# A decoder layer with a mixture of experts: a new SBUF layout, an earlier first weight tile, a ninth tile, 4 MB up tiles, and two biases moved

**Trace summary.** One profiled execution on the slowest core, in us unless ns is written; L12 is line 12 of the kernel. 1 busy time (PEld: TensorE's weight loads), 2 busy tenths in 40 slices (PEclk: granted clock), 3 DMA queues, 4 the chain that ended last, 5 costly groups with the idle time before them and its releaser, 6 DMA issues.

```text
span 1203.4 us, 13199 instructions
## 1 busy us (share of the span) xinstructions
PE 1146.7 (95%) x5377; PEld 534.3 (44%) x5377; DVE 404.5 (34%) x668; ACT 226.2 (19%) x350; POOL 32.0 (3%) x41
## 2 busy tenths in 40 slices
PE   9999999999999999999998999999989999998998
PEld 7788788883333333333333333333333333333332
DVE  4765556863223222322222222222222222222221
ACT  3545547431000000101100000000000000000001
POOL 0001232000000000000000000000000000000000
PEclk9999999999998999999999999999999999999999
DMA  9754655599999999999999999999999999999996
GB/s 351 251 182 148 209 168 162 175 411 429 427 426 423 413 426 426 428 430 427 428 426 428 428 429 428 427 428 428 429 429 427 427 428 427 428 429 426 429 427 255
DMA packets 52322, 454.87 MB, mean 378 GB/s; under 512 B 4368, under 2 KB 4528, under 8 KB 27504
## 3 DMA queue, kind: packets, MB, share of 16 engines
q1 hardware_dynamic: 50816, 449.69, 90.2%
q0 software_dynamic: 784, 2.38, 0.6%
q10 hardware_dynamic: 672, 2.03, 0.5%
HBM read 453.04 MB, written 1.05 MB: 377 GB/s over the span
## 4 chain that ended last, share of the span: by engine, by line
PE 55%; DMA 39%; DVE 2%; issue 1%; ACT 1%; SPq 0%; DVEq 0%
PE PS L1500 19%; DMA prob_raw<-in_w_mlp 16%; DMA merge_raw<-in_w_mlp 12%; DMA raw<-in_w_mlp 12%; PE PS L1506 10%; PE PS L1303 5%; PE PS L1305 5%; PE PS L1304 5%; PE PS L1536 3%; PE PS L1475 2%; PE PS L1320 1%; PE PS L1482 1%; PE PS L1488 1%; PE PS L1527 1%; PE PS L1490 1%
## 5 line engine op out<-in xcount | busy, mean ns | idle before, releaser
L1500 PE MATMUL PS<-raw,XG 128*64 128x512 f32 x544 | 123.2, 595 | 11.2 <-DMA raw<-in_w_mlp 11.2
L1208 DVE TENSOR_SCALAR hT<-PS 128x512 f32<-128x512 f32 x32 | 22.1, 692 | 318.0 <-PE PS L1500 318.0
L806 ACT ACTIVATE hT<-hT 128x512 f32<-128x512 f32 x31 | 19.5, 630 | 553.3 <-DVE hT L1208 553.3
L1500 PE MATMUL PS<-merge_raw,XG 128*64 128x512 f32 x480 | 107.3, 596 | 5.4 <-DMA merge_raw<-in_w_mlp 5.0
L884 DVE TENSOR_TENSOR rest<-raw,mix_hi 128x2048 fp32r<-128x2048 f32 x38 | 86.9, 2290 | 48.6 <-ACT mix_hi L652 48.4
L1139 DVE COPY XG<-PS 128x512 f32<-128x512 f32 x32 | 22.1, 692 | 229.3 <-PE PS L1482 229.3
L1146 DVE TENSOR_TENSOR X<-X,PS 128x512 f32<-128x512 f32 x120 | 74.4, 681 | 53.2 <-PE PS L1536 53.2
L1303 PE MATMUL PS<-mix_hi,hTh 128*128 128x512 f32 x224 | 89.0, 397 | 0.6 <-DVE rest L884 0.5
L1305 PE MATMUL PS<-mix_hi,hTl 128*128 128x512 f32 x224 | 88.6, 396 | 0.0
L1304 PE MATMUL PS<-rest,hTh 128*128 128x512 f32 x224 | 88.2, 394 | 0.0
L652 ACT ACTIVATE mix_hi<-raw 128x2048 fp32r<-128x2048 f32 x38 | 72.6, 1914 | 42.6 <-PE PS L1305 39.6
(11 more groups left out here) (267 smaller groups left out, 1254.7 us busy)
## 6 DMA issues: line engine op xcount, KB each, us to landing
raw<-in_w_mlp SPq DMA_DIRECT2D x48, 2048.0 KB, 34.0
merge_raw<-in_w_mlp SPq DMA_DIRECT2D x47, 2048.0 KB, 32.5
gate_raw<-in_w_mlp SPq DMA_DIRECT2D x24, 2048.0 KB, 31.8
value_raw<-in_w_mlp SPq DMA_DIRECT2D x24, 2048.0 KB, 32.4
hi_raw<-in_w_mlp SPq DMA_DIRECT2D x24, 2048.0 KB, 32.5
prob_raw<-in_w_mlp SPq DMA_DIRECT2D x24, 2048.0 KB, 33.9
raw<-in_w_in SPq DMA_DIRECT2D x24, 1024.0 KB, 5.2
raw<-in_w_mem_kv SPq DMA_DIRECT2D x4, 1024.0 KB, 5.1
```

Source lines behind the costliest of these rows:

```text
L1208: dve.tensor_scalar(glu, PS[:, 0:1024:2], LIMIT, None, ALU.min).then_inc(swi, 1)
L1500: mm = pe.matmul(PS[h * SL:(h + 1) * SL, n * 512:(n + 1) * 512], XG[:, 2 * u + c, :], tile[:, cols], start=False, stop=(u == W1U - 1 and c ...
```

**Old kernel.**

| | before |
|---|---|
| time, median of 3 (lowest to highest) | 1206.01 us (1205.09 to 1206.44) |
| the profiled execution | 1205.45 us, span 1203.4 us |
| TensorE (PE) busy | 1146.7 us, 95% |
| VectorE, ScalarE, GpSimd busy | 404.5, 226.2, 32.0 us |
| moved by DMA, mean rate | 454.87 MB, 378 GB/s |
| chain that ended last | PE 55%, DMA 39% |

**Task.**

```python
x = x + y @ w_out                                    # end of the mixer
xt = rms_norm(x, g_ffn)
top_v, top_e = lax.top_k(xt @ w_router + b_router, 4)
wts = softmax(top_v)
# for each expert e, its tokens:
hdn = xblk @ w_mlp1[e] + b_mlp1[e]                   # 1024 -> 2048, f32
act = min(glu, 7) * sigmoid(1.702 * glu) * (clip(lin) + 1)
y += wts * (act @ w_mlp2[e] + b_mlp2[e])             # 1024 -> 1024, f32
```

**Modification.** The loads get a new order at the start: the tile of slot 7 is asked for when the branch ret1 is done (before the last mixer unit), then slots 2, 0, 1, 3, 4, 5, 6. The second down tile of item 0 (load 9) gets a place of its own outside the ring, in three pieces of other tensors, and is used once. From item 4 on, two up tiles are loaded by one 4 MB transfer into two neighbouring slots, when both are free; the rows of a partition are then four neighbouring rows of w_mlp1 and not two. For that the layout in SBUF is rearranged (not shown). The four late tasks of the down bias are left out; each is now one more product in a scatter of items 2 to 5. The bias of w_mlp1 is fetched earlier, and its second part is made on GpSimd and not on VectorE. The columns of the token transposes follow the new order of rows.

```diff
+SINGLE_ITEMS = 4
+FIRST_ORDER = (7, 2, 0, 1, 3, 4, 5, 6)
+EXTRA = ("down", 0, 1)
 LAST_BANK = {(0, 0): 4, (0, 1): 3, (1, 0): 7, (1, 1): 5}
 SLOT = {load: n % SLOTS_N for n, load in enumerate(LOADS)}
-USE = {load: n // SLOTS_N for n, load in enumerate(LOADS)}
+
+
+def in_pairs(load):
+    return load[0] == "up" and load[1] >= SINGLE_ITEMS
+
+
+LANDED_AT, LANDED, loaded = {}, {}, [0] * SLOTS_N
+for _load in LOADS:
+    LANDED_AT[_load] = SLOT[_load] - _load[2] % 2 * in_pairs(_load)
+    loaded[SLOT[_load]] += not (_load == EXTRA or in_pairs(_load) and _load[2] % 2)
+    LANDED[_load] = loaded[LANDED_AT[_load]]
...
-LATE = [("cnt",), ("off",), ("tabT",), ("tab",)] + [("b2", t, n) for t in range(TT) for n in range(2)]
+LATE = [("cnt",), ("off",), ("tabT",), ("tab",)]
+B2_ITEM = 2
...
+            def load_w1_half(e, u, tile, landed):
+                rows = w1[e, 512 * (u // 2):512 * (u // 2) + 512, :].rearrange("(p k) n -> p k n", k=4)
+                sp.dma_start(tile.rearrange("p (k n) -> p k n", k=2), rows[:, 2 * (u % 2):2 * (u % 2) + 2, :]).then_inc(landed, 16)
+
+            def load_w1_pair(e, u, pair, landed):
+                sp.dma_start(pair[:, :], w1[e, 256 * u:256 * u + 512, :].rearrange("e (p k) n -> p (e k n)", k=4)).then_inc(landed, 16)
+
+            def load_w2(e, v, tile, landed):
+                sp.dma_start(tile, w2[e, 4 * v * P:(4 * v + 4) * P, :].rearrange("e (p k) n -> p (e k n)", k=4)).then_inc(landed, 16)
+
+            def first_round(slot):
+                if slot == 7:
+                    sp.wait_ge(unit_used, UNITS_DONE[GI["br_ret1"]])
+                elif slot == 2:
+                    sp.wait_ge(unit_used, UNITS_DONE[GI["br_mem1"]])
+                    sp.wait_ge(silu_done, 2)
+                elif slot == 0:
+                    sp.wait_ge(y_done, 4)
+                elif slot == 1:
+                    sp.wait_ge(b1l, 1)
+                elif slot == 3:
+                    sp.wait_ge(unit_used, max(m for m in SPLIT_UNITS if HI_SLOT[SPLIT_UNITS.index(m)] == MIX_HL) + 1)
+                elif slot == 4:
+                    sp.wait_ge(unit_used, N_MIX - 2)
+                else:
+                    sp.wait_ge(unit_used, N_MIX)
+                kind, j, u = LOADS[slot]
+                load_w1_half(j, u, ring[slot], ring_in[slot])
...
+                if m == N_MIX - 1:
+                    first_round(FIRST_ORDER[0])
+                if m == UNITS_DONE[GI["gate0"]]:
+                    for half in range(2):
+                        sp.dma_start(b1raw[32 * half:32 * half + 32, :], a["b_mlp1"][0]).then_inc(b1_in, 16)
...
+            for slot in FIRST_ORDER[1:]:
+                first_round(slot)
+            rows = w2[EXTRA[1], 4 * EXTRA[2] * P:4 * (EXTRA[2] + 1) * P, :].rearrange("(p k) n -> p k n", k=4)
+            sp.wait_ge(lg_parts, 1)
+            sp.dma_start(mT_rows.rearrange("p (k n) -> p k n", k=2), rows[:, 1:3, :]).then_inc(extra_in, 16)
+            sp.wait_ge(xt_done, 2 * TT)
+            sp.dma_start(extra[3], rows[:, 3, :]).then_inc(extra_in, 16)
+            sp.wait_ge(sq_done, sum(SQUARES))
+            sp.dma_start(extra[0], rows[:, 0, :]).then_inc(extra_in, 16)
...
+            for n, load in enumerate(LOADS[:-IU]):
+                kind, j, u = load
+                if n < SLOTS_N or load == EXTRA or in_pairs(load) and u % 2:
+                    continue
+                slot_used(n - SLOTS_N + in_pairs(load))
                 tile, landed, _ = weight_tile(kind, j, u)
-                if kind == "up":
-                    load_w1(slice(j, j + 1), u, tile, landed)
+                if in_pairs(load):
+                    load_w1_pair(slice(j, j + 1), u, pairs[SLOT[load] // 2], landed)
+                elif kind == "up":
+                    load_w1_half(j, u, tile, landed)
...
+                for u in (0, 2):
+                    sp.wait_ge(up_used, W1U * (j - 1) + u + 2)
+                    _, landed, _ = weight_tile("up", j, u)
+                    load_w1_pair(e, u, pairs[SLOT["up", LOOPED, u] // 2], landed)
...
+            pool.wait_ge(task_done, TASKS[("pv",) + out_block(NH - 1)] + 1)
             pool.memset(b1s[64:P, :].bitcast(F32), 0.0).then_inc(zeroed, 1)
+            pool.wait_ge(b1h, 1)
+            pool.tensor_tensor(b1s[32:64, :], b1raw[32:64, :], b1s[32:64, :].bitcast(F32), ALU.subtract).then_inc(b1l, 1)
...
+                rows = [tile[:, c * D:(c + 1) * D] for c in range(4)]
+                if isinstance(j, int) and ("down", j, v) == EXTRA:
+                    rows, landed, count = extra, extra_in, 16 * 3
...
+                        with_b2 = isinstance(i, int) and i - B2_ITEM == 2 * t + n
+                        if with_b2:
+                            pe.wait_ge(b2_in, 32)
+                            pe.matmul(scatter_bank(t, n), tabT[:, 1, t * P:(t + 1) * P], b2s[:, n * 512:n * 512 + 512], start=True, stop=False)
+                        pe.matmul(scatter_bank(t, n), ST[rows, t * P:(t + 1) * P], Y[rows, :], start=not with_b2, stop=True).then_inc(sc_pe, 1)
```

More of the change, by code:

```diff
@@ L75 @@
 SLOTS_N = 8
+SINGLE_ITEMS = 4
+FIRST_ORDER = (7, 2, 0, 1, 3, 4, 5, 6)
+EXTRA = ("down", 0, 1)
 LAST_BANK = {(0, 0): 4, (0, 1): 3, (1, 0): 7, (1, 1): 5}
 SLOT = {load: n % SLOTS_N for n, load in enumerate(LOADS)}
-USE = {load: n // SLOTS_N for n, load in enumerate(LOADS)}
+def in_pairs(load):
[5 more added lines that the diff above has]
+    LANDED[_load] = loaded[LANDED_AT[_load]]
 LAST_DOWN = [(len(LOADS) + v) % SLOTS_N for v in range(W2U)]
 assert not set(LAST_DOWN) & {SLOT[load] for load in LOADS[-IU:]}
+assert all(SLOT[load] % 2 == load[2] % 2 for load in LOADS) and LOADS[SLOTS_N + 1] == EXTRA
 Q_GROUPS = ["rqk", "mq", "mk", "cq", "ck"]
@@ L219, in build @@
         first.close()
[L220 to L226, removed]
+        raw_tile = sb("raw", [P, 8192])
+        raw = [raw_tile[:, 2048 * i:2048 * i + 2048] for i in range(MIX_RING)]
         first = ExitStack()
@@ L230, in build @@
         hT = sb("hT", [P, KC, S])
+        heads = ExitStack()
+        mix_hi = [sb(f"mix_hi{i}", [P, 2048], F32R, scope=heads) for i in range(MIX_HL)]
+        mix = ExitStack()
+        qTs = {g: sb(f"qT_{g}", [P, 4, S], scope=mix) for g in ("rqk", "mq", "mk")}
+        bg = sb("bg", [P, 2, 512], scope=mix)
+        qTs.update({g: sb(f"qT_{g}", [P, 4, S], scope=mix) for g in ("cq", "ck")})
+        mix.close()
+        mix = ExitStack()
+        oT_homes = {(br, p): sb(f"oT_{br}{p}", [P, 4, S], F32R, scope=mix)
+                    for br, p in (("moba", 0), ("ret", 0), ("unused", 0), ("ret", 1), ("mem", 0), ("mem", 1))}
@@ new lines, in build @@
+        mem = sb("mem", [P, TT, D], scope=mix)
+        V = {g: sb(f"V_{g}", [P, TT, 512], scope=mix) for g in ("rv", "cv", "mv", "rg")}
+        gates = sb("gates", [P, TT, 3 * D], scope=mix)
+        tq = [sb(f"tq{i}", [P, TT, 512], scope=mix) for i in range(2)]
+        PTs = sb("PTs", [P, 2048], scope=mix)
+        hTl = sb("hTl", [P, KC, S], F32R, scope=mix)
+        PT = [PTs[:, i * 512:(i + 1) * 512] for i in range(4)]
+        o_ret = sb("o_ret", [P, TT, 512], scope=mix)
+        b2_rows = sb("b2_rows", [P, D], scope=mix)
@@ new lines, in build @@
+        oT_homes["moba", 1] = sb("oT_moba1", [P, 4, S], F32R, scope=mix)
+        oTp = {br: [oT_homes[br, p] for p in range(2)] for br in ("moba", "ret", "mem")}
+        alibi = sb("alibi", [P, 384], scope=mix)
+        mix.close()
+        heads.close()
+        head_tile = sb("head_raw", [P, 8192])
+        first = ExitStack()
+        sb("branch_values", [P, 4096 + 2048], scope=first)
+        mix_hi.append(sb(f"mix_hi{MIX_HL}", [P, 2048], F32R, scope=first))
+        first.close()
+        value_tile = sb("value_raw", [P, 8192])
@@ new lines, in build @@
+        first = ExitStack()
+        sb("gates_kept", [P, 6144], scope=first)
+        b1raw = sb("b1raw", [P, 2048], scope=first)[0:64, :]
+        first.close()
+        gate_tile = sb("gate_raw", [P, 8192])
+        b1s = sb("b1s", [P, FF2], F32R)
+        XG = sb("XG", [P, KC, SL])
+        AT = sb("AT", [P, KC, SL])
+        Y = sb("Y", [P, 512])
+        R = sb("R", [P, 512])
+        SG = sb("SG", [P, TT, SL])
+        SS = sb("SS", [P, TT, 2 * SL])
+        ST = sb("ST", [P, S])
+        BL = sb("BL", [P, 4, SL], F32R)
@@ L231, in build @@
+        ends = sb("ends", [P, 128 + D + D + 384])
+        b2s = ends[0:NE, 128:128 + D]
+        SS2 = ends[:, 0:256].rearrange("p (t s) -> p t s", t=TT)
+        STL = ends[:, 256:768]
+        AT2 = ends[:, 768:1280].rearrange("p (k s) -> p k s", s=SL)
+        Y2 = ends[:, 1280:1792]
+        X = sb("X", [P, TT, D])
         first = ExitStack()
@@ L278, in build @@
         items = sb("items", [1, MAX_ITEMS + 2], I32)
[L280 to L299, removed]
         probs = [hx[:, i // 2, (i % 2) * 512:(i % 2) * 512 + 512] for i in range(4)]
@@ L311, in build @@
         warm_tile = tq[1][:, 0, 0:P]
[L312 to L337, removed]
```

(66 more changed lines are left out.)

**Predicted.** The prediction took the expert stage to be bound by its weight stream. Start -1, gaps -1.5, end +3 and rate -2 summed to -1.5 us, so 1204.5 us, range 1200 to 1209.

**After the run.** The kernel needs nearly the same time, 0.41% less.

The changed kernel takes 1201.12 us (median of 6 runs, 1198.76 to 1202.89) against 1206.22 us before (6 runs). The ratio is 0.9959 with a 95% interval of 0.9946 to 0.9972: 5.1 us faster, between 3.4 and 6.5 us. The profiled execution took 1201.06 us, span 1199.3 us. TensorE (PE) is busy for 1148.5 us and GpSimd for 37.0 us, the mean DMA rate is 379 GB/s, and the chain that ended last is now 67% PE and 27% DMA.

The account below looks back on a forecast made before the run.

Parts of the forecast that it names:

- TensorE frees the slots no sooner: Start of the weight stream: TensorE was taken to free the ring's slots at unchanged times, limiting the earlier load's gain.
- The head start: Start of the stream: first load about 6 us earlier plus a ninth tile, counted as 1 us of gain, not 4.9.
- way to slower: Strongest slower case: rate stays 428 GB/s, pairs drain the queue near item 4, tail loses 3 us: 1209 us; slower 0.20.
- The fall of the stream around item 3: Stream gaps at item 3's late tasks, 422 and 412 GB/s: without the four bias tasks all 1.5 us come back.
- The end: Last item: with pairs the third up tile must wait until the fourth has landed, some 3 us of loss.
- The rate: Weight stream: fewer transfers per item and longer runs, allowed 0 to 4 us of gain, 2 us in the likeliest case.
- The likeliest of the stated outcomes: Whole kernel time within 0.2% of before, chance 0.43, against 0.37 for faster and 0.20 for slower.

**Why the prediction was right in its direction and too small.**

**The main cause.** The kernel is 5.1 us faster, and the largest part comes from the rearranged layout in SBUF. With the layout alone (and with it the up bias on GpSimd, another order of the first loads, and the new split of the up rows, which the mixer doesn't read) it takes 1202.64 us against 1206.08 us, 3.4 us less (1.9 to 4.3 us by its interval). Putting the up bias back on VectorE in the changed kernel leaves it at 1201.25 us, level with 1201.12 us, so it isn't that. With the new layout the back-to-back products of the mixer follow each other every 227 ns and not every 231 ns, and the stretch from 75 us to the first expert product takes 200.7 us and not 203.3 us, 2.5 us less (the rest of the 3.4 us is within the interval). The weight stream follows the slots that the mixer and the first item free, so it starts that much sooner and keeps the lead. Which tensor's place does it was not tried; in the trace of the kernel before, the products of the same kind of weight tiles with mTh and mTl already come every 227 ns, and only those with hTh, hTl or a branch's output are slower, so the place of these is the likely cause.

**The step that failed: "TensorE frees the slots no sooner".** The forecast took the layout for a matter of where loads may go, and the mixer's pace for fixed, so it put at nothing what was worth about 3.4 us. Item 0 started at 275.65 us and not at 277.48 us in the profiled executions, and load 12 went out at 298.69 us and not at 300.53 us.

**The head start, forecast at 1 us and not 4.9.** Right in its mechanism, somewhat small. Leaving out the early and the ninth tile costs 1.2 us with pairs, the 4 MB transfers (1202.34 against 1201.12 us, by intervals that overlap), and 2.0 us without (1203.29 against 1201.27 us). Much of the rest of the 4.9 us is lost where it was said: the rate between 270 and 330 us falls from 427 and 428 GB/s to 412 and 420, a loss of 30 us x (16 + 7) / 428 = 1.6 us (the 427 and 428 are those without the two tiles). With pairs more is lost between 360 and 420 us; the forecast had that only in its way to slower, as pairs that drain the queue near item 4. The rates are 420 and 419 GB/s against 429 and 433 without the head start; against 428 that is 30 us x (8 + 9) / 428 = 1.2 us. With the early tile alone the queue runs dry sooner, at 379 GB/s from 270 to 300 us.

**The fall of the stream around item 3, forecast to come back in full, 1.5 us.** This term missed. Moving the down bias alone mends the fall between 360 and 420 us (429 and 428 GB/s for 422 and 412), so its cause was named rightly. But on the old layout that alone takes 1206.28 us against 1206.30 us, with an interval of plus or minus 1 us, and on the new layout it takes 1203.29 us against 1202.64 us. Why the bytes that it regains between 360 and 420 us don't show in the time stays open. The traces of the two kernels with the new layout show only that it is gone before the end: with the bias moved the first expert product starts 1.12 us sooner, and the last wait for a landing ends only 0.96 us sooner. In the changed kernel there is a fall anyway (420 and 419 GB/s), of pairs and head start together: it is absent with 2 MB transfers (427 and 428) and absent with pairs but no head start (429 and 433).

**The end, forecast at 3 us of loss.** Right. Loading the last two items' up tiles by 2 MB takes the kernel from 1201.12 to 1198.37 us, 2.75 us; the third up tile of the last item then starts at 1164.09 us and not at 1166.40 us, without a wait.

**The rate, allowed 0 to 4 us, 2 in the likeliest case.** Right, a little small. From 600 to 1100 us it is 430 GB/s with 4 MB transfers and 428 with 2 MB ones on the same layout, 500 us x 2 / 428 = 2.3 us on this stretch alone. The Trainium skill, DMA: Bandwidth & Descriptors, section "Measured (HBM→SBUF, 128 partitions, SWDGE, issued from GpSimd)", has rates that still rise from 1 MB to 16 MB transfers; these traces agree in direction, though here the loads are issued by another engine. With the cost at the end and the fall around item 3, pairs come out even: without any the kernel takes 1201.27 us.

The sum was -1 - 1.5 + 3 - 2 = -1.5 us. As measured it is about -3.4 for the layout, -1.2 to -2.0 for the head start, nothing for the down bias, and nothing for pairs (+2.75 at the end, about -2.9 before it). The time lies in the forecast range of 1200 to 1209 us, but near its lower end, because the layout's term was missing. That it lies inside is in part luck: the room below 1204.5 us was left for the rate, and the layout filled it, while the 1.5 us of the down bias did not come. The likeliest of the stated outcomes, within 0.2%, did not come either; the kernel is 0.4% faster.

**What to carry to other kernels.**

When a change moves tensors about, look at the pace of the instructions that read them, from start to start, in a stretch that the change was not aimed at: 4 ns on several hundred back-to-back products were the largest part here. A transfer sent ahead is worth only the time until the next slot that is freed late; count which load has the least lead. Larger transfers may pay in a stream and cost at its end, so use them in the middle and go back to small ones for the last item.

**What the runs showed of the hardware.**

The place of tensors in SBUF changed the pace of TensorE: from start to start a product took 227 ns and not 231 ns, the same in every trace of either layout, at a granted clock of 1.00. In the old layout the products with two of the tensors (mTh, mTl) ran at 227 ns beside the others' 231.

With pairs TensorE's waits for a landing are fewer and longer (up to 3.0 us, before up to 1.2 us between 600 and 1100 us), and after some of them the granted clock fell to half, its level of 1.2 GHz. Timeline and windows of the kernel after around one of them:

```profile
636.55 8.41 PE L1530 MATMUL PS<-head_raw,XG 128*64 128x512 f32 x32 [3.00 <-DMA head_raw<-in_w_mlp]
```
```profile
636.60:639.00 2.40, 2.40 (x6) 0.72 (x8) 0.00 (x0) 0.00 (x0) 0.00 (x0) 0.50 1.03 437
640.00:644.00 4.00, 4.00 (x22) 1.32 (x20) 0.00 (x0) 0.00 (x0) 0.00 (x0) 1.00 1.03 438
```

The 32 products then took 8.41 us and not 7.04 to 7.09 us. Of the 17 waits from 600 to 1100 us the clock fell after six: both of 3.00 us, and four of the eight of 2.33 to 2.38 us. Two waits of nearly the same length, one without and one with a fall, and what came next:

```profile
725.09 7.09 PE L1530 MATMUL PS<-gate_raw,XG 128*64 128x512 f32 x32 [2.35 <-DMA gate_raw<-in_w_mlp]
754.33 8.78 PE L1530 MATMUL PS<-head_raw,XG 128*64 128x512 f32 x32 [2.37 <-DMA head_raw<-in_w_mlp]
783.54 7.09 PE L1530 MATMUL PS<-raw,XG 128*64 128x512 f32 x32 [0.66 <-DMA raw<-in_w_mlp]
```

The products after the second wait took 1.69 us longer, and the next wait is shorter by as much (0.66 us), so it cost nothing here, while DMA is the limit. With 2 MB tiles the granted clock stays at 1.00 from 600 to 1100 us.

While GpSimd made the second part of the up bias, a VectorE operation that takes 2.29 us elsewhere took 5.33 us (timeline of the kernel after):

```profile
211.32 4.94 POOL L646 TENSOR_TENSOR b1s<-b1raw,b1s 32x2048 fp32r<-32x2048 f32 x1 [2.93 <-ACT b1s L818]
213.07 5.33 DVE L927 TENSOR_TENSOR rest<-raw,mix_hi 128x2048 fp32r<-128x2048 f32 x1 [0.16 <-ACT mix_hi L698]
```

From 213.07 us GpSimd still had 211.32 + 4.94 - 213.07 = 3.2 us to go, and VectorE was 3.0 us late. The Trainium skill, SBUF — State Buffer, section "SBUF: two separate sides", says that the two share a port pair which one holds for a whole instruction while the other waits; the trace agrees. TensorE didn't wait for it, so it cost no time. With that operation back on VectorE the same split took 2.29 us.
